# First modulation round of the second hosting projection: from VectorE sums to TensorE products

**Trace summary.** One profiled execution on the slowest core, in us unless ns is written; L12 is line 12 of the kernel. 1 busy time (PEld: TensorE's weight loads), 2 busy tenths in 40 slices (PEclk: granted clock), 3 DMA queues, 4 the chain that ended last, 5 costly groups with the idle time before them and its releaser, 6 DMA issues. The chain is left out here.

```text
span 2552.7 us, 35100 instructions
## 1 busy us (share of the span) xinstructions
PE 2211.4 (87%) x14023; PEld 1197.4 (47%) x14024; DVE 856.7 (34%) x1532; ACT 372.9 (15%) x627; POOL 140.6 (6%) x206
## 2 busy tenths in 40 slices
PE   6999977998888865996797888886899999989999
PEld 2444744443333323444432333223566777766776
DVE  1564667410000006868622100001453233492001
ACT  1000413111111111015111111111151000110000
POOL 1001010000000012000000000001110010000000
PEclk8999988999999986999799999998899999999999
DMA  9767421999999966780499999997323886534442
GB/s 351 294 252 297 151 69 76 393 423 422 423 422 423 422 270 211 281 315 6 152 416 421 423 423 423 423 423 305 140 96 142 307 301 235 170 104 149 149 150 81
DMA packets 176956, 697.43 MB, mean 273 GB/s; under 512 B 14149, under 2 KB 72517, under 8 KB 114416
## 3 DMA queue, kind: packets, MB, share of 16 engines
q1 hardware_dynamic: 159456, 624.86, 62.8%
q0 software_dynamic: 11968, 51.00, 5.6%
q10 hardware_dynamic: 5456, 20.53, 2.2%
HBM read 673.09 MB, written 22.20 MB: 272 GB/s over the span
## 5 line engine op out<-in xcount | busy, mean ns | idle before, releaser
L1626 PE MATMUL bank<-ring,arena 128*32 128x512 f32 (+1 forms) x3072 | 356.9, 613 | 79.6 <-DMA ring<-moe_w_up 52.8
L510 PE MATMUL bank<-ring,actT 128*128 128x512 f32 x768 | 339.3, 602 | 4.2 <-DMA ring<-ab_w_in 3.0
L2737 PE MATMUL bank<-actT,ring 128*128 128x256 f32 x1344 | 293.3, 379 | 0.0
L2737 PEld LDWEIGHTS bank<-actT,ring 128*128 128x128 f32 x1344 | 255.2, 190 | 42.3 <-issue 8.6
L1626 PEld LDWEIGHTS bank<-ring,arena 128*32 128x32 f32 x3072 | 100.3, 112 | 330.8 <-issue 329.0
L1643 PE MATMUL bank<-arena 128*32 128x512 f32 (+1 forms) x2048 | 226.6, 594 | 25.7 <-ACT arena L1717 24.8
L510 PEld LDWEIGHTS bank<-ring,actT 128*128 128x128 f32 x768 | 146.9, 193 | 195.6 <-issue 191.3
L1758 DVE TENSOR_TENSOR arena<-arena,bank 128x512 f32<-128x512 f32 x32 | 22.0, 688 | 612.9 <-ACT arena L1715 612.9
L587 DVE SCALAR_TENSOR_TENSOR arena<-ring,cols,arena 128x2048 f32<-128x2048 f32 x70 | 162.7, 2349 | 78.2 <-DMA ring<-ada_w 76.9
L2094 PEld LDWEIGHTS bank<-arena 128*128 128x128 bf16 x2448 | 139.9, 99 | 32.3 <-issue 26.8
L2749 PE MATMUL bank<-ring,arena 128*128 128x512 f32 x352 | 154.6, 593 | 0.0
(11 more groups left out here) (459 smaller groups left out, 2054.7 us busy)
## 6 DMA issues: line engine op xcount, KB each, us to landing
ring<-moe_w_gate SPq DMA_DIRECT2D x128, 1024.0 KB, 24.5
arena<-moe_w_down SPq DMA_DIRECT2D x128, 1024.0 KB, 21.7
ring<-ada_w SPq DMA_DIRECT2D x72, 1024.0 KB, 7.5
ring<-ffn_w SPq DMA_DIRECT2D x66, 1024.0 KB, 5.3
ring<-moe_w_up SPq DMA_DIRECT2D x64, 1024.0 KB, 23.7
actT<-moe_w_up SPq DMA_DIRECT2D x64, 1024.0 KB, 24.6
arena<-ada_w POOLq DMA_DIRECT2D x24, 1024.0 KB, 9.6
made_scratch<-arena ACTq DMA_DIRECT2D x32, 512.0 KB, 7.8
```

The source lines that it names most:

```text
L510: mm = nc.tensor.matmul(self.bank[g % 6][:, :], lhsT(m, k), halves[k // 4][:, k % 4, :], start=(k == 0), stop=(k == KT - 1))
L1626: mm = nc.tensor.matmul(bank[j // 2][Q * q:Q * q + Q, :], A(XS + P * kt + Q * q, Q), weights(j, own, q, k * DE, DE), start=(kt == 0), stop ...
L2737: mm = nc.tensor.matmul(bank[2 - 2 * (j % 2) + which][:, f * SEQ:(f + 1) * SEQ], w[:, k, f * P:(f + 1) * P], self.actT[:, k * T:k * T + SE ...
```

**Timings so far.**

| | us |
|---|---|
| median of 3 runs | 2556.48 |
| lowest and highest run | 2555.92, 2559.42 |
| the profiled execution's own time | 2554.5 |
| its span | 2552.7 |
| TensorE busy | 2211.4 (87%) |
| VectorE busy | 856.7 (34%) |
| ScalarE busy | 372.9 (15%) |
| GpSimd busy | 140.6 (6%) |
| hosting stage of the change, first product to last | 990.8 to 1136.5 of the span |

**Reference program.**

```python
def ada_mod(cvec, w, b):
    return jnp.split(jax.nn.silu(cvec) @ w + b, 6, axis=-1)   # w: 1024 x 6144, float32

for i in range(DEPTH):                                         # second block
    sh1, sc1, g1, sh2, sc2, g2 = [t[:, None, :] for t in ada_mod(c, ada_w[i], ada_b[i])]
    if i % 2 == 0 or ctx_needed:
        csh1, csc1, cg1, csh2, csc2, cg2 = ada_mod(c_ctx, ada_w[i], ada_b[i])
```

**Patch.** The first round of the second hosting projection is put on TensorE. Its eight units are multiplied there between the groups, and VectorE leaves them out, as it does with the first round of the first hosting projection already.

```diff
 BOTH = ((0, 1), (0, 2), (1, 0), (2, 0))
-AB_ON_PE, C_ON_PE = (0,), ()
+AB_ON_PE, C_ON_PE = (0,), (0,)
 AB_SUMS, C_SUMS = 14336, 10240
```

**Outcome.** The kernel now needs 0.52% more time.

| | before | after |
|---|---|---|
| median of 6 runs, us | 2556.31 | 2569.39 |
| lowest and highest run | 2555.92, 2559.85 | 2565.57, 2578.59 |
| the profiled execution's own time | 2554.5 | 2570.4 |
| hosting stage, its first product to the next stage's first | 990.81 to 1138.33 = 147.52 | 991.22 to 1154.78 = 163.56 |
| the rest of the span | 2405.2 | 2405.0 |

The ratio is 1.0052, 95% interval 1.0034 to 1.0071: slower by 13.1 us, half a per cent. In the two profiled executions the whole difference, 16.0 us, lies inside the hosting stage.

A forecast was written before the change was run, and what follows sets the result against it. The prediction took TensorE to bound the hosting stage. Products less the add-up, +6.2 us, and a load stall, +5 us, made about +11 us: 2567.0 us, range 2560.0 to 2572.5.

The forecast's parts named there:

- TensorE bounds the stage, and relieving VectorE saves nothing: Hosting stage: TensorE is busy nearly throughout at full clock, so taking away VectorE's 16 passes over a unit saves nothing itself.
- The products less the add-up cost +6.2 us: Hosting stage: four single units and two pairs add 8.8 us; the add-up's 2.0 and its 0.6 us wait go.
- A stall of 4 to 6 us, once: Hosting stage: TensorE wants the third unit near 1017, its load lands at 1021 to 1023; later units have time.
- It ends not slower if the units land in time, at about +4 us: Strongest way to end not slower: earlier load at 1002, products partly hidden in TensorE's gaps, 2560.5 us; within 0.2% given 0.15.

**Why the prediction was right, and which term was too small.**

With the first round's eight units (1 MB each of the matrix for the modulation rows) put on TensorE, between the projection's groups of products, the kernel took 2569.39 us where it had taken 2556.31, +13.1 us. The prediction was 2567.0 us, about +11, and the measured time lies in its range of 2560.0 to 2572.5. The main cause is a wait of TensorE for the DMA: the units that it now multiplies itself must have landed when it comes to them, and the third and fourth, asked for at 1009.07 and 1009.67, came at 1024.09 and 1026.55, when TensorE had been done with the group ahead of them since 1016.7. With the same two units multiplied two groups later, and as many products, nothing was waited for, and the kernel took 2558.33 us, 11 us less than the changed one.

**"TensorE bounds the stage, and relieving VectorE saves nothing": right.** VectorE's busy time fell from 856.7 to 822.0 us, and the stage grew all the same. The one thing that TensorE had waited for from VectorE, 0.62 us ahead of the add-up (the products by which TensorE summed VectorE's total over the partitions), went away with the add-up.

**"The products less the add-up cost +6.2 us": right in the trace.** From the distances of the groups' ends after the change, a single unit costs 1.19 us and a pair 2.05 us, so four and two of them 8.86 us. The add-up and the wait ahead of it had cost 2.74 us: 9.61 us between the two groups' ends around it, 6.87 elsewhere, as ScalarE's copies of the finished groups show in the trace before (start, length, and the wait ahead of it in brackets):

```profile
1062.73 0.60 ACT L562 ACTIVATE arena<-bank 128x512 f32<-128x512 f32 x1 [6.27 <-PE bank L510]
1072.34 0.60 ACT L562 ACTIVATE arena<-bank 128x512 f32<-128x512 f32 x1 [9.01 <-PE bank L510]
```

Net +6.1 us. With the third and fourth unit two groups later, and no wait, the stage from its first group's end was longer than before by 5.8 us, the 5.8 that this order gives. The timed median of that run was +2.1 us with an interval from -0.3 to +7.7, so the timed runs don't confirm the 6 us by themselves; the trace does.

**"A stall of 4 to 6 us, once": the right wait, under-sized.** In the profiled execution it is 10.65 us: the pair of units behind the third group took 12.70 us where a pair takes 2.05. Two things were missed. The load was put at 1021 to 1023 from VectorE's wait before the change, where the second unit landed at 1021.88, 13.7 us after the request (the third, asked for 1.1 us behind it and not with it, took 14.9). After the change the third unit took 15.0 us, and the fourth, which was not counted, landed 2.46 us behind it. And the clock was not thought of. At full clock the fourth unit and the next group take 0.99 and 7.07 us from start to start; behind 1026.55 they took 1.86 and 7.77. That is 1.6 us lost to the lower clock, and the other 9.1 us are the loads. The Trainium skill, page "TensorE: Matmul & The Clock Gate", section "HAM oscillation — how this bites in real kernels", tells of this in a kernel that waits for a DMA at every tile: the wait brings the array's clock down to half, and the work behind it starts slow. The trace agrees: a granted clock of 1.00 up to the wait, 0.71 on average over it, 0.50 right behind it.

The terms add up in the profiled executions: +6.1 for the products, +10.65 for the wait, and -0.75 because the first group was shorter by that (9.38 us after, 10.13 before), +16.0, as the stage shows. The timed medians split otherwise: the kernel with the two units later is 2.1 us slower than before, and the changed one 11.1 us slower than that, as it is by 10.98 us in the traces. So the wait costs about 11 us either way, twice what was forecast, and what the timed runs leave open is how much of the products' 6 us they pay. That the total came out only 2.4 us off is in part luck: with 6.1 and 10.65 us it would have been 2573.1 us, past the end of the range.

**What made the wait.** Not the new order: with the products on TensorE and the units where VectorE had had them, TensorE waited 8.97 us for one unit at the same place, and the kernel took 2571.89 us. Two things together make it. The six slots of the ring through which all weights come are full when the stage begins, and the third unit's load goes into a slot that the second group releases when it ends, one group ahead of the unit's use, and a group is 6.87 us. And such a load takes 14 to 17 us in that stretch, because GpSimd's transfers (1 MB of residual rows, 1 MB of small vectors, 0.25 MB of biases) run on the same DMA engines: the engines' busy share was 1.03 to 1.04 from 1009 to 1024, and GpSimd's queue took 36.6% of their time from 1000 to 1025. With these put off until after the sixth group the third unit came in time, the fourth cost 1.37 us, the clock stayed at 1.00, and the kernel took 2564.60 us. The Trainium skill says as much in "DMA: Bandwidth & Descriptors", section "Issuing engines are not separate DMA queues": transfers of all issuing engines run on the same 16 DMA engines and interleave. The trace agrees, with 15.0 us for the load beside GpSimd's transfers and 7.5 us without them. How much each of the three transfers adds wasn't tried. Nor was another order of the loads: the slot that came free at 1001.62 went to the third 512 columns' first half, which landed 9.5 us later and was not used before 1037.18. By an estimate from the loads issued there, the third unit's load in its place would have landed near 1011, in time, and the fourth's, in the slot of 1008.65 whose load took 12.9 us, near 1021.5, still some 4 us late.

**"It ends not slower if the units land in time, at about +4 us": priced 2 us too low in the trace.** Its condition, the third 512 columns' first load asked for at 1002, came true at 1001.62, but the units' loads stood behind it and landed late. With the units two groups later, and so in time, the stage grew by 5.8 us: nothing hid in gaps of TensorE's, which stood still for 2.46 us in all of the stage before. By time that kernel couldn't be told from the one before.

**What to carry to other kernels.**

When work moves from an engine that had slack to the one that sets the pace, its inputs move with it: VectorE's wait of 18.54 us for its second unit cost nothing before, and a wait of 7.4 us of TensorE's for such a load moved the end. Before such a change, go through the ring or pool of buffers and find the first load whose buffer is freed inside the stage; the time that a load takes in that very stretch, with all other transfers in it, less the time from that release to the use, is the wait. If it is positive, move the use later: here the change cost 6 us in the trace with the third and fourth unit two groups later, and 17 us otherwise, both from the first group's end. No run made it pay, because the engine that was relieved was not the one that set the pace.

**What the runs showed of the hardware that was not expected.**

Five microseconds of idle products (their result is read by nothing) ahead of a wait did not keep TensorE's clock up in the one run that had them: with 1.83 and 1.39 us of waiting left and a 1.06 us unit between them, the granted clock was still 1.00 during the waits and 0.62 and 0.69 in the work behind. In the run with GpSimd's transfers put off, a single wait of 1.37 us left it at 1.00.

The first group of the stage takes a different time from one profiled execution to another, though TensorE's work ahead of it is the same in all these kernels: 10.13, 9.38, 9.46 and 9.37 us in four of them, 7.14 and 7.15 in two. The granted clock of the first 4 us was 0.50 in the longest and 1.00 in a short one. What decides it no run here shows. It is up to 3 us, so a difference of a few us between two profiles has to be read from behind that group. The Trainium skill, page "TensorE: Matmul & The Clock Gate", section "Part 1: The HAM clock gate (the "warmup" mystery)", says that how much work runs before the clock rises differs between runs of the same kernel; these six traces, though of six kernels, agree. The spread of the timed runs, 18 us with the two units later and 13 us in the changed kernel, was not explained.
